# Two more raw-weight places for the first own products, with the first pair's keys in the stage buffer, the caches asked earlier and the own rows' parts made earlier

## The chip, the cores and the metric

The kernel runs on the 8 cores of one Trainium2 chip, one program, with no exchange between the cores. Core c computes the last 128 of its first 128*(c+1) prompt tokens (the tokens before them are carried because scans and attention need them, and are padded with zeros to 1024) and the 4 new tokens of sample c. The metric is the device time of the slowest core in microseconds (us). Before the change the median of three runs is 692.08 us (691.57 to 693.62).

## The reference, cut to what matters

```python
h = rms_norm(x, norm_pre_mix); proj = h @ w_in
xa, u, q, k, v, gates = split(proj)
ya = rglru(conv4(xa))        # r, i = sigmoid(block-diagonal products); a = exp(-8 softplus(-lam) r)
                             # h_t = a_t h_(t-1) + sqrt(1 - a_t^2) i_t xc_t
yb = glu(gelu(s5(u)))        # complex diagonal state space, 32 groups
yc = dilated_window_attention(q, k, v, caches)   # 12 heads of 64, windows (128,1), (512,4), (2048,16)
g = sigmoid(gates)
merged = g0*(ya @ w_proj_a) + g1*(yb @ w_proj_b) + g2*(yc @ w_proj_c)
x = x + rms_norm(merged @ w_out)
x = x + rms_norm(relu(rms_norm(x) @ mlp_w1)^2 @ mlp_w2)
```

Keys, values, the convolution's last inputs and the states are outputs too.

## The kernel before, in words

The weights are one stream of 148 tiles of 128 columns (512 KB each in float32). Tiles 0 to 21 are **the tape**: u (4), xa (6), and k and v of six head pairs (12), each multiplied with all 1028 tokens. From tile 22 on, the products are over the core's 132 **own** tokens alone: six q tiles (22 to 27), 24 gate tiles (28 to 51), then GLU, the three projections, `out`, `up` and `down`. Own product number e is written `("own", e)`; e = 0 to 5 are q, e = 6 and 7 the first two gates. These first eight (`EARLY`) are multiplied straight from the raw float32 tile (`whole_product`, L1768). From e = 8 on the weight is first split into a high part (ScalarE, `weight_high`, L757) and a low part (VectorE, `weight_low`, L1102), and the operand `h_own` is needed in parts as well: they are made by the step `h_parts` (ScalarE L803 and L804, VectorE L1409).

**One list sets the order of every engine.** `PROG` is a list of items; each engine runs through the same list and does its share of each item, in that order, waiting where the share has a wait. Around the end of the tape the list reads (r is the recurrence gate, i the input gate of one of six tiles of the RG-LRU):

- tile 20, third quarter: `gate_i 3`; fourth: `gated 3`, `root 3`; tile 21, second quarter: `scan 3`
- tile 21, fourth quarter: `gate_r 4`, `conv 5`
- own 0; own 1, `gate_i 4`, `tape_end`; own 2, `gate_r 5`, `gated 4`, `root 4`; own 3
- own 4, `gate_i 5`, `scan 4`; own 5, `gated 5`, `root 5`, `lru_end`, `h_parts`; own 6, `q_spread`; own 7, `scan 5`, `far`; own 8; own 9, `s_new`, `scores 0`, ...

An RG-LRU tile m goes: `conv` (VectorE), `gate_r` and `gate_i` (TensorE L1727 and L1736 into banks 6 and 7, then tanh on ScalarE L904, L796, L798, and tanh and exp L913, L914), `gated` (VectorE L1367, L1369), `root` (ScalarE L918, L919), `scan` (VectorE, six instructions ending with the scan L1382 and two copies). `gate_i m` may overwrite banks 6 and 7 once ScalarE has read `gate_r m`, and the other way round.

**SyncE (SP) issues the weight loads and the stores.** At the first quarter of tile n it asks for weight n + 3 (`weight`, L543), and at the last quarter it stores tile n - 1 (`store`, L550); at the last quarter of tile 21 it stores tile 20 and then tile 21 too. `store(n)` first waits until VectorE has scaled tile n (`scaled`). VectorE scales tile 21 (`tape_scaled`, L1276 and L1278) only at own 0, that is behind `conv 5`. In the own part `weights_due` asks for the weights whose raw place is free. A place is free once its tile was split, or for an unsplit tile once its product was made. There are four places (`w_raw`), used round robin (`raw_slot`): 22 goes to place 2, 23 to 3, 24 to 0, 25 to 1, 26 to 2, and so on. Weights 22, 23 and 24 are asked for at tiles 19, 20 and 21; 25 at own 0.

**GpSimd (POOL) issues other loads.** `cache_load` brings one tile of keys and one of the values' cache: number 0 at `s5_end`, number n + 1 at `root n`. At `tape_end` it waits for the last stores, loads the new keys and values, keys and values of head pair 1 into `stage` (the buffer of the tape's stores, now free), three tables and the S5 output. At `lru_end` it waits until the sixth scan is over (`lru_h`), since the pair buffer `kv0` shares bytes with the second scan buffer `lb1`, and loads head pair 0 into `kv0`, and a mask. At `far` it copies the strided keys of pair 0 (`far_keys`, L704), which TensorE needs for `scores 0` (L1810, L1813).

The region S of the on-chip memory ends with `yg` (S5 outputs until they are stored), and later holds `tail_hi` (the high part of every third gate weight from tile 32 on).

Of the kernel before, what the change touches and what calls it, by code (L numbers as in the profile page):

```python
# [22 lines left out]
P = 128  # L23
D = 1024
KD = D // P
T = 1024
# [11 lines left out]
L = 8  # L38
# [20 lines left out]
T_U, T_XA = S5W // P, LRU // P  # L59
TAPE = [("u", n) for n in range(T_U)] + [("xa", n) for n in range(T_XA)] + [x for w in range(HP) for x in (("k", w), ("v", w))]  # L60
NTAPE = len(TAPE)
# [47 lines left out]

RAW, RAW_S, RAW_H, RAW_E = 4, 1, 5, 5
TAPE_SLOTS, GATE_SLOTS, LATE_SLOTS = (0, 1), (0, 1, 2), (0, 1, 3, 4, 5, 6)
HL_S = 4
SUMS = 3
SQ_RING = 4


MIDDLE_RAW = [*range(RAW), *range(RAW + RAW_S + RAW_H, RAW + RAW_S + RAW_H + RAW_E), RAW]


def raw_slot(i):
    if i < I_GLU:
        return i % RAW
    return (i - I_OUT) % (RAW + RAW_S + RAW_H) if i >= I_OUT else MIDDLE_RAW[(i - I_GLU) % len(MIDDLE_RAW)]


# [93 lines left out]
def _late(e, *names):  # L221
    LATE.setdefault(e, []).extend((x, 0) if isinstance(x, str) else x for x in names)


_late(1, "tape_end")
_late(EARLY - 3, "lru_end", "h_parts")
_late(EARLY - 2, "q_spread")
_late(EARLY - 1, "far")
_late(EARLY + 1, "s_new", ("scores", 0), ("exp", 0), ("vT", 0))
# [50 lines left out]
def hybrid_layer(nc, t):  # L280
    v, s, pe, gp = nc.vector, nc.scalar, nc.tensor, nc.gpsimd
    with ExitStack() as ctx:
# [3 lines left out]
        def sems(name, n):  # L286
            return [sem(f"{name}{i}") for i in range(n)]
# [123 lines left out]
        kv0 = at("S", "kv0", [P, 2, T])  # L411
        assert used["S"] <= 80256
        lb = [lb0, at("S", "lb1", [P, NL], off=LB1_AT)]
        tail_hi = at("S", "tail_hi", [P, KD, P], F32R, 80256)
        kv = [kv0[:], stage[:, :, 0:T]]

        z = at("S", "z", [P, K_B, M], off=0)
        og = at("S", "og", [P, KD, M], off=0)
# [24 lines left out]
        def raw(i):  # L443

            x = raw_slot(i)
            if x >= RAW + RAW_S + RAW_H:
                return raw_e[:, x - RAW - RAW_S - RAW_H]
            return w_raw[:, x] if x < RAW else raw_s[:, x - RAW] if x < RAW + RAW_S else raw_h[:, x - RAW - RAW_S]
# [11 lines left out]
        ps = ctx.enter_context(nc.psum_tensor("ps", [P, 8, 512], F32))  # L460


        w_in = sems("w_in", RAW + RAW_S + RAW_H + RAW_E)
        w_half, w_used = sem("w_half"), sem("w_used")
        low_weight = sem("low_weight")
        gains_in, const_in, s5_par_in = sem("gains_in"), sem("const_in"), sem("s5_par_in")
# [68 lines left out]
        @block.sync  # L535
        def _(sy):
            def weight(i):

                last = last_user(raw_slot, i)
                if last is not None:  # L540
                    (parts_made if split(last) else tile_read)(sy, last)
                cols = P * TILE_K.get(i, KD)
                sy.dma_start(raw(i)[:, 0:cols], t["w"][i][:, 0:cols]).then_inc(w_in[raw_slot(i)], 16)  # L543

            def store(n):

                kind, m = TAPE[n]
                sy.wait_ge(scaled, n + 1)
                to = t["u_d"][m * P:(m + 1) * P] if kind == "u" else t["keep"][KEEP_ROW[kind] + m]
                sy.dma_start(to, stage[:, n % 2]).then_inc(stored[n % 2], 16)  # L550

            def tape_stored(n):

                sy.wait_ge(stored[n % 2], 16 * (n // 2 + 1))
                if n:
                    sy.wait_ge(stored[(n - 1) % 2], 16 * ((n - 1) // 2 + 1))

            def u_load(c):
                j0, nj = S5_JS[c]
                wait(sy, s5_out, c - 1)  # L560
                for tau in range(L):
                    sy.dma_start(uch[tau * GC:(tau + 1) * GC, c % 2, 0:2 * nj, 1:C + 1],
                                 t["u_d"][:, tau * C:(tau + 1) * C].rearrange("(g c) k -> c g k", c=GC)[:, 2 * j0:2 * (j0 + nj)]
                                 ).then_inc(ug_in[c % 2], 16)

            sy.dma_start(gains[:], t["gains"]).then_inc(gains_in, 16)
            for k in range(KD):
                sy.dma_start(x_raw[:, k], t["x"][:, k]).then_inc(x_in[k], 16)
                if k == 0:
                    weight(0)  # L570
                if k == 2:
                    for dst, name in ((s5_in, "s5_par"), (bc_in, "s5_bc"), (s5_d, "s5_d"), (s0, "s0")):
                        sy.dma_start(dst[:], t[name]).then_inc(s5_par_in, 16)
                if k == 4:
                    weight(1)
            for dst, name in ((ones, "ones"), (ident, "ident"), (glu_b, "glu_b"), (lam, "lam"), (lru_w, "lru_w"), (lru_par, "lru_par"),
                              (lru_cs, "lru_cs"), (reset, "reset")):
                sy.dma_start(dst[:], t[name]).then_inc(const_in, 16)
            weight(2)

            def u_ready():
                tape_stored(T_U - 1)
                sy.wait_ge(us_zero, 1)
                new = t["u_d"][:, T:N].rearrange("(g c) n -> c g n", c=GC)
                for a in range(2):
                    for tau in range(TS):
                        row = (a * TS + tau) * GC
                        sy.dma_start(us[row:row + GC, a], new[:, :, tau], allow_slow_non_contiguous=True).then_inc(us_in, 16)
                for c in range(2):
                    u_load(c)  # L590

            asked = NTAPE + RAW - 2

            def weights_due(at):
                nonlocal asked
                while asked + 1 < I_GLU + RAW and slot_due(asked + 1, at):
                    asked += 1
                    weight(asked)

            for item in PROG:  # L600
                name, n = item[:2]
                if name == "tile" and item[2] == 0:
                    weight(n + RAW - 1)
                elif name == "tile" and item[2] == 3:
                    if n:
                        store(n - 1)
                    if n == T_U:
                        u_ready()
                    if n == NTAPE - 1:
                        store(n)  # L610
                elif name == "taps":
                    sy.wait_ge(s5_kpad, n + 1)
                    wait(sy, s5_out, n - 1)
                    for tau in range(L):
                        off = (L - 1 - tau) * GC
                        nj = S5_JS[n][1]
                        sy.dma_start(toep[tau * GC:(tau + 1) * GC, n % 2, 0:2 * nj], kpad[:, 0:2 * nj, off:off + P]).then_inc(toep_in[n % 2], 16)
                elif name == "out" and n + 2 < S5_N:
                    u_load(n + 2)
                elif name == "own" and LAST_TILE[n] < I_GLU:  # L620
                    weights_due(LAST_TILE[n])
                elif name == "pv":
                    if n > 1:

                        sy.wait_ge(sa_pv, 1)
                        for x in range(n - 2, RAW_E if n == HP - 1 else n - 1):
                            weight(I_GLU + RAW + x)
                elif name == "late_loads":
                    sy.wait_ge(lru_h, T_XA)
                    sy.dma_start(t["ya"], ya[:]).then_inc(ya_out, 16)  # L630

                    sy.wait_ge(low_made["h"], len(K_PAIRS))
                    sy.wait_ge(whole_made["h"], len(K_PAIRS))
                    sy.wait_ge(own_mm, EARLY)
                    sy.dma_start(x_own[:], t["x"][:, :, F0:N]).then_inc(x_own_in, 16)
                    for i in range(I_GLU + RAW + RAW_E, NSTREAM):
                        if i == I_GLU + RAW + RAW_E:

                            sy.wait_ge(at_pv, HP)
                        if i == I_OUT + RAW + RAW_S:  # L640

                            sy.wait_ge(merged_n, 2 * KD)
                        weight(i)
            for half, ks in enumerate(K_HALVES):
                sy.wait_ge(y_made, half + 1)
                sy.dma_start(t["y"][:, ks], ogy[:, ks]).then_inc(y_stored, 16)
            sy.wait_ge(y_stored, 32)
            sy.wait_ge(ya_out, 16)
            sy.wait_ge(st_out, 32)
# [3 lines left out]
        def _(pool):  # L653
# [54 lines left out]
            for item in PROG:  # L708
# [14 lines left out]
                elif name == "root":  # L723
                    if n + 2 < T_XA:
                        lru_load(n + 2)
                    cache_load(n + 1)
                elif name == "tape_end":
                    pool.wait_ge(mm_done, NTAPE)
                    tape_stored(NTAPE - 1)
                    for x, row in enumerate((R_K, R_V)):  # L730
                        pool.dma_start(kvn[:, x], t["keep"][row:row + HP, :, T:N].rearrange("h p n -> p h n")).then_inc(new_in, 16)
                    pair_load(1)
                    for dst, table in ((bias, "bias"), (sbias, "sbias"), (tsel, "tsel")):
                        pool.dma_start(dst[:], t[table]).then_inc(tab_in, 16)
                    pool.wait_ge(y_out, 16 * L)
# [1 line left out]
                elif name == "lru_end":  # L737

                    pool.wait_ge(lru_h, T_XA)
                    pool.wait_ge(lru_mm, 2 * T_XA)  # L740
                    pair_load(0)
                    pool.dma_start(omask[:], t["omask"]).then_inc(omask_in, 16)


# [1343 lines left out]
```

## Time and profile before

| | |
|---|---|
| median of the runs | 692.08 us (691.57 to 693.62) |
| the profiled execution | 691.41 us |
| its span, core 2 (slowest) | 689.3 us |
| spans of the eight cores | 676.1 to 689.3 us |
| mean granted TensorE clock, core 2 | 0.937 |
| TensorE busy | 606.6 us, 88% |
| VectorE busy | 485.7 us, 70% |
| ScalarE busy | 295.4 us, 43% |
| GpSimd busy | 42.5 us, 6% |
| moved by DMA | 115.45 MB, 167 GB/s |

The span is from the first to the last instruction of the slowest core; the execution's own time is 2.1 us longer. "L12" in a row is line 12 of the kernel. A row of the timeline gives start, duration, engine, line, operation, what it writes and reads, and in brackets how long the engine stood idle before it and what ended that. The chain of waits is the work that ended last, followed back from the last instruction. The page gives its shares as TensorE 56%, VectorE 23%, issue 8%, ScalarE 6%, DMA 6%.

### The profile page before, as it was taken

The numbers are of one execution on the slowest core, as the hardware profiler recorded it, in microseconds if no ns is written. First come the engines' busy times: TensorE is split into PE (matmuls) and PEld (weight loads), VectorE is DVE, ScalarE is ACT, GpSimd is POOL, SyncE is SP. The second block draws the span as 40 slices with busy tenths as digits, with TensorE's granted clock in tenths as the row PEclk, the third lists the DMA queues.
The fourth block names the chain that finished last, engine by engine and source line by source line (L and its number), as shares of the span: only waits on it lengthen the run. The fifth ranks groups of instructions, "written<-read, shape, count | busy, mean of one in ns | idle before, by whom it ended". The sixth has DMA issues, their size and how long they took to land.

```text
span 689.3 us, 12198 instructions; the slowest of 8 cores (676.1 to 689.3 us)
## 1 busy us (share of the span) xinstructions
PE 606.6 (88%) x4846; PEld 553.6 (80%) x4846; DVE 485.7 (70%) x1021; ACT 295.4 (43%) x504; POOL 42.5 (6%) x64
## 2 busy tenths in 40 slices
PE   2799999969999999999967369999999679887995
PEld 2699999869899998898946237679999678776995
DVE  2889999898878637677874815445625569999883
ACT  4730101111111203866667525436513566776771
POOL 0000000000000011222103021120000000000000
PEclk9999999987898999999987669999999999998998
DMA  8706274423332445545449552633894969889940
GB/s 230 256 22 138 58 147 115 86 54 70 92 72 86 112 129 172 146 133 135 122 140 315 176 207 94 212 125 128 270 288 152 313 252 334 254 285 292 290 164 32
DMA packets 47352, 115.45 MB, mean 167 GB/s; under 512 B 10896, under 2 KB 20432, under 8 KB 47296
## 3 DMA queue, kind: packets, MB, share of 16 engines
q1 hardware_dynamic: 42816, 98.55, 47.1%
q0 software_dynamic: 4480, 16.12, 8.0%
q8 instruction: 39, 0.64, 0.4%
q14 instruction: 17, 0.14, 0.1%
HBM read 99.72 MB, written 12.84 MB: 163 GB/s over the span
## 4 chain that ended last, share of the span: by engine, by line
PE 56%; DVE 23%; issue 8%; ACT 6%; DMA 6%; SPq 1%; POOL 0%; DVEq 0%; ACTq 0%; POOLq 0%
PE ps L1626 22%; PE ps L1792 8%; PE ps L1768 7%; PE ps L1797 4%; DVE xc L1010 3%; DMA x_raw<-in_x 2%; PE ps L1853 2%; DVE xc L1382 2%; PE ps L1897 2%; DVE sums L1428 2%; PE ps L1716 1%; DVE ext_lo L1102 1%; DMA raw_h<-in_w 1%; PE ps L1876 1%; DVE hid_hl L1409 1%
## 5 line engine op out<-in xcount | busy, mean ns | idle before, releaser
L1626 PE MATMUL ps<-xg_hi,w_hi 128*128 128x344 f32 x528 | 119.8, 336 | 18.3 <-DVE w_lo L1102 12.9
L1626 PE MATMUL ps<-xg_lo,w_hi 128*128 128x344 f32 x528 | 115.7, 329 | 0.0
L1626 PE MATMUL ps<-xg_hi,w_lo 128*128 128x344 f32 x528 | 114.9, 327 | 0.0
L1626 PEld LDWEIGHTS ps<-xg_hi,w_hi 128*128 128x128 f32 x528 | 90.6, 197 | 27.7 <-DVE w_lo L1102 13.2
L1626 PEld LDWEIGHTS ps<-xg_lo,w_hi 128*128 128x128 f32 x528 | 92.3, 196 | 0.0
L1626 PEld LDWEIGHTS ps<-xg_hi,w_lo 128*128 128x128 f32 x528 | 91.8, 195 | 0.0
L757 ACT ACTIVATE w_hi<-w_raw 128x1024 fp32r<-128x1024 f32 x45 | 47.2, 1051 | 68.1 <-PE ps L1626 67.6
L1428 DVE TENSOR_REDUCE sums<-ps 128x132 f32<-128x264 f32 x64 | 27.5, 429 | 30.2 <-PE ps L1797 29.9
L1792 PE MATMUL ps<-h_hl,w_hi 128*128 128x264 f32 x200 | 31.3, 300 | 7.7 <-DVE w L1102 7.7
L1102 DVE TENSOR_TENSOR w_lo<-w_raw,w_hi 128x1024 fp32r<-128x1024 f32 x22 | 26.8, 1220 | 11.5 <-ACT w_hi L757 11.5
L894 ACT ACTIVATE yg<-ps 128x102 f32<-128x102 f32 (+1 forms) x6 | 1.5, 249 | 76.9 <-PE ps L1716 76.9
L1102 DVE TENSOR_TENSOR w<-w_raw,w_hi 128x1024 bf16<-128x1024 f32 x23 | 28.2, 1231 | 8.6 <-ACT w_hi L757 8.5
L1792 PEld LDWEIGHTS ps<-h_hl,w_hi 128*128 128x128 f32 x200 | 26.5, 194 | 9.4 <-issue 9.3
L1792 PE MATMUL ps<-hid_hl,ext_hi 128*128 128x264 f32 x176 | 28.3, 306 | 0.3 <-issue 0.2
L1102 DVE TENSOR_TENSOR ext_lo<-raw_h,ext_hi 128x1024 bf16<-128x1024 f32 x21 | 25.2, 1218 | 2.4 <-ACT ext_hi L757 2.4
L1102 DVE TENSOR_TENSOR ext_lo<-w_raw,ext_hi 128x1024 bf16<-128x1024 f32 x18 | 21.9, 1220 | 6.8 <-ACT ext_hi L757 6.8
L1768 PEld LDWEIGHTS ps<-h_own,w_raw 128*128 128x128 f32 x128 | 17.1, 214 | 10.8 <-issue 10.8
L1792 PE MATMUL ps<-h_hl,ext_hi 128*128 128x264 f32 x144 | 21.8, 293 | 4.1 <-DVE ext_lo L1102 4.1
L1792 PEld LDWEIGHTS ps<-hid_hl,ext_hi 128*128 128x128 f32 x176 | 24.2, 201 | 0.6 <-DVE ext_lo L1102 0.3
L757 ACT ACTIVATE ext_hi<-raw_h 128x1024 fp32r<-128x1024 f32 x21 | 21.9, 1052 | 4.8 <-PE ps L1797 2.4
L1768 PE MATMUL ps<-h_own,w_raw 128*128 128x132 f32 x128 | 18.1, 306 | 6.5 <-DMA w_raw<-in_w 6.5
L1010 DVE SCALAR_TENSOR_TENSOR xc<-lx,lru_par,xc 128x1031 f32<-128x1031 f32 x18 | 23.3, 1294 | 0.6
(338 smaller groups left out, 1172.3 us busy)
## 6 DMA issues: line engine op xcount, KB each, us to landing
w_raw<-in_w SPq DMA_DIRECT2D x86, 512.0 KB, 5.6
raw_h<-in_w SPq DMA_DIRECT2D x35, 512.0 KB, 5.9
out_keep<-stage SPq DMA_DIRECT2D x18, 514.0 KB, 5.5
x_raw<-in_x SPq DMA_DIRECT2D x8, 514.0 KB, 11.0
raw_s<-in_w SPq DMA_DIRECT2D x7, 512.0 KB, 6.2
lx<-out_keep POOLq DMA_DIRECT2D x6, 512.0 KB, 4.4
stage<-out_keep POOLq DMA_DIRECT2D x6, 512.0 KB, 5.6
kv<-out_keep POOLq DMA_DIRECT2D x6, 512.0 KB, 4.3
```

The source lines that it names most:

```text
L757: s.activation(flat(parts_of(i)[0])[:, 0:cols], raw(i)[:, 0:cols], ACT.Copy).then_inc(w_half, 1)
L1010: step(v.scalar_tensor_tensor(out=out, in0=a, scalar=x, in1=b, op0=op, op1=op2))
L1102: v.tensor_tensor(lo, raw(i)[:, 0:cols], hi.bitcast(F32), ALU.subtract).then_inc(low_weight, 1)
L1382: step(v.tensor_tensor_scan(out=x[:], data0=a[:], data1=b[:], initial=0.0, op0=ALU.mult, op1=ALU.add))
L1409: v.tensor_tensor(to, source, hi.bitcast(F32), ALU.subtract).then_inc(low_made[name], 1)
L1428: v.tensor_reduce(sums[:, e % SUMS], got, AXIS.X, ALU.add).then_inc(own_sum, 1)
L1626: mm = pe.matmul(set_piece(b, q), w[:, b, k], x[:, k, piece], start=(k == 0 and part == 0), stop=(k == KD - 1 and part == 2))
L1768: mm = pe.matmul(ps[:, BANK[e], 0:M], w[:, w0 + k], WHOLE[kind][:, k], start=(k == 0), stop=(k == kts - 1))
L1792: pe.matmul(ps[:, BANK[e], 0:2 * M], w_h[:, w0 + k], hl[:, KD * x + k].rearrange("p a n -> p (a n)"), start=(x == 0 and k == 0), stop=False)
L1797: mm = pe.matmul(ps[:, BANK[e], 0:M], w_l[:, w0 + k], whole[:, KD * x + k], start=False, stop=(x == len(parts) - 1 and k == kts - 1))
L1853: mm = pe.matmul(out[:, cols], vn[0:k, 4 * c + x, rows], pt[0:k, a, P * (2 + c) + RQ * x:P * (2 + c) + RQ * x + RQ], start=False, stop=(c ...
L1897: mm = pe.matmul(ps[0:HQ, 6 + half, 0:AW // 2], pts[0:m, j], vc[:, j, cols] if j < KT else vnew[:, half], start=(j == 0), stop=(j == KT))
```

## The change

Two places `raw_x` of 4 KB per partition are laid at the end of region S, over the S5 outputs and later under `tail_hi`. Weights 22 and 23 go there; the following weights move two places back in the ring, so that 24, 25, 26 and 27 use places 2, 3, 0 and 1. SP asks for 24, 25 and 26 at tiles 19, 20 and 21 in place of 22, 23 and 24. It asks for 22 and 23 at the item `gate_r 4`, after waits for the S5 outputs' stores. `h_parts` moves from own 5 to own 2, behind `root 4` in the list. `cache_load` is called twice at `root 0`, `root 1` and `root 2` in place of once at every root. Pair 0 (with pairs 2 and 4) goes to `stage` and is loaded at `tape_end`; pair 1 (with 3 and 5) goes to `kv0` and is loaded at `lru_end`.

```diff
-RAW, RAW_S, RAW_H, RAW_E = 4, 1, 5, 5
+RAW, RAW_S, RAW_H, RAW_E, RAW_X = 4, 1, 5, 5, 2
...
 def raw_slot(i):
+    if i < NTAPE:
+        return i % RAW
+    if i < NTAPE + RAW_X:
+        return RAW + RAW_S + RAW_H + RAW_E + i - NTAPE
     if i < I_GLU:
-        return i % RAW
+        return (i - RAW_X) % RAW
...
-_late(EARLY - 3, "lru_end", "h_parts")
+_late(2, "h_parts")
+_late(EARLY - 3, "lru_end")
...
+        raw_x = at("S", "raw_x", [P, RAW_X, KD * P], off=SIZE["S"] - 4 * RAW_X * KD * P)
...
-        kv = [kv0[:], stage[:, :, 0:T]]
+        kv = [stage[:, :, 0:T], kv0[:]]
...
-            asked = NTAPE + RAW - 2
+            asked = NTAPE + RAW_X + RAW - 2
...
                 if name == "tile" and item[2] == 0:
-                    weight(n + RAW - 1)
+                    weight(n + RAW - 1 + (RAW_X if n + RAW > NTAPE else 0))
...
+                elif name == "gate_r" and n == L // 2:
+
+                    sy.wait_ge(y_out, 16 * L)
+                    sy.wait_ge(st_out, 32)
+                    for x in range(RAW_X):
+                        weight(NTAPE + x)
...
                 elif name == "root":
                     if n + 2 < T_XA:
                         lru_load(n + 2)
-                    cache_load(n + 1)
+                    if n < T_XA // 2:
+                        cache_load(2 * n + 1)
+                        cache_load(2 * n + 2)
...
-                    pair_load(1)
+                    pair_load(0)
...
                     pool.wait_ge(lru_h, T_XA)
                     pool.wait_ge(lru_mm, 2 * T_XA)
-                    pair_load(0)
+                    pair_load(1)
```

`L // 2` is 4, so the new branch of SP is taken at `gate_r 4`.

## Rows read from the trace of the kernel before

**Rows 1.** The spans and granted clocks of the cores: the slowest core.

```profile
core 2: 689.3 us, clock 0.937
```

**Rows 2.** Busy us of each engine by stretch (instructions), granted clock, DMA share, GB/s.

```profile
250.00:330.00 80.00, 78.26 (x516) 70.98 (x514) 54.71 (x68) 44.74 (x55) 16.10 (x28) 1.00 0.55 151
...
356.00:363.00 7.00, 2.91 (x12) 1.24 (x12) 2.49 (x3) 4.28 (x10) 1.22 (x2) 0.52 0.74 210
...
420.00:500.00 80.00, 78.97 (x792) 64.60 (x791) 42.35 (x81) 43.22 (x87) 10.97 (x10) 1.00 0.55 179
```

**Rows 3.** The chain of waits from 350 us: start, us, what.

```profile
356.24 0.34 SPq L550
...
356.62 6.80 DMA w_raw<-in_w
...
363.55 5.28 PE ps L1768 x32
368.83 1.06 PE ps L1727 x8
...
393.93 0.53 POOL kv L679
394.45 5.10 DMA kv<-out_keep
...
399.63 1.80 POOL far_k L704
...
401.67 1.22 PE ps L1810 x4
```

**Rows 4.** The timeline of TensorE alone: start, us, work, idle time before it.

```profile
346.86 3.87 PE L1768 MATMUL ps<-h_own,w_raw 128*128 128x132 f32 x32
...
351.68 2.07 PE L1768 MATMUL ps<-h_own,w_raw 128*128 128x132 f32 x16
```

**Rows 5.** SP's own timeline, then the landing of weights asked near 357 us.

```profile
341.63 14.95 SPq L550 DMA_DIRECT2D out_keep<-stage  x2
...
DMA to landing us min/median/max: 6.8/7.2/7.6
```

**Rows 6.** The timeline of all engines, 354 to 394 us.

```profile
356.13 1.22 DVE L1367 SCALAR_TENSOR_TENSOR xc<-lx,xc 128x1031 f32<-128x1031 f32 x1
...
359.34 0.27 ACT L904 ACTIVATE la<-ps,lru_half 128x7 f32<-128x7 f32 x1 [2.67 <-PE ps L1727]
...
361.75 1.06 ACT L918 ACTIVATE la<-la 128x1031 f32<-128x1031 f32 x1
...
362.82 1.28 ACT L919 ACT_TABLE_LOAD   x1
...
365.21 1.23 DVE L1010 SCALAR_TENSOR_TENSOR lb<-la,lb 128x1031 f32<-128x1031 f32 x1 [6.72 <-ACT lb L919]
...
369.92 0.69 ACT L796 ACTIVATE lx<-ps,lru_half 128x512 f32<-128x512 f32 x1 [1.21 <-PE ps L1727]
...
372.03 1.25 ACT L913 ACTIVATE lb<-la,lru_k 128x1031 f32<-128x1031 f32 x1
...
374.46 0.26 ACT L815 ACTIVATE q_sb<-ps 128x128 f32<-128x128 f32 x1
374.58 1.23 DVE L1369 SCALAR_TENSOR_TENSOR la<-la,lb 128x1031 f32<-128x1031 f32 x1 [1.32 <-ACT la L914]
...
379.18 0.41 ACT L803 ACTIVATE h_hl<-h_own 128x264 fp32r<-128x264 f32 x1
...
381.68 1.04 ACT L757 ACTIVATE w_hi<-w_raw 128x1024 fp32r<-128x1024 f32 x1
...
382.75 1.23 DVE L1102 TENSOR_TENSOR w<-w_raw,w_hi 128x1024 bf16<-128x1024 f32 x1 [0.83 <-ACT w_hi L757]
...
386.79 1.23 DVE L1102 TENSOR_TENSOR w<-w_raw,w_hi 128x1024 bf16<-128x1024 f32 x1
387.93 1.23 DVE L1010 SCALAR_TENSOR_TENSOR lb<-la,lb 128x1031 f32<-128x1031 f32 x1
```

More of the change, by code:

```diff
@@ L116 @@
 SQ_RING = 4
-MIDDLE_RAW = [*range(RAW), *range(RAW + RAW_S + RAW_H, RAW + RAW_S + RAW_H + RAW_E), RAW]
+MIDDLE_RAW = [*((x - RAW_X) % RAW for x in range(RAW)), *range(RAW + RAW_S + RAW_H, RAW + RAW_S + RAW_H + RAW_E), RAW]
 def raw_slot(i):
+    if i < NTAPE:
+        return i % RAW
+    if i < NTAPE + RAW_X:
+        return RAW + RAW_S + RAW_H + RAW_E + i - NTAPE
     if i < I_GLU:
-        return i % RAW
+        return (i - RAW_X) % RAW
     return (i - I_OUT) % (RAW + RAW_S + RAW_H) if i >= I_OUT else MIDDLE_RAW[(i - I_GLU) % len(MIDDLE_RAW)]
@@ L413, in hybrid_layer @@
         lb = [lb0, at("S", "lb1", [P, NL], off=LB1_AT)]
+        raw_x = at("S", "raw_x", [P, RAW_X, KD * P], off=SIZE["S"] - 4 * RAW_X * KD * P)
+        assert LB1_AT + 4 * NL <= SIZE["S"] - 4 * RAW_X * KD * P
         tail_hi = at("S", "tail_hi", [P, KD, P], F32R, 80256)
-        kv = [kv0[:], stage[:, :, 0:T]]
+        kv = [stage[:, :, 0:T], kv0[:]]
         z = at("S", "z", [P, K_B, M], off=0)
@@ L445, in raw @@
             x = raw_slot(i)
+            if x >= RAW + RAW_S + RAW_H + RAW_E:
+                return raw_x[:, x - RAW - RAW_S - RAW_H - RAW_E]
             if x >= RAW + RAW_S + RAW_H:
@@ L460, in hybrid_layer @@
         ps = ctx.enter_context(nc.psum_tensor("ps", [P, 8, 512], F32))
-        w_in = sems("w_in", RAW + RAW_S + RAW_H + RAW_E)
+        w_in = sems("w_in", RAW + RAW_S + RAW_H + RAW_E + RAW_X)
         w_half, w_used = sem("w_half"), sem("w_used")
```

## The prediction

> **What bounds the kernel now.** I read the spans first: core 2 is the slowest, 689.3 us [rows 1]. The profiled execution took 691.41 us, 0.67 below the median of the runs, 692.08; I work on the first and add 0.67 at the end. The busy table by stretches came next: TensorE is busy 78.3 of 80 us before 330 us and 79.0 of 80 from 420 to 500 us, but 2.9 of 7 at a granted clock of 0.52 around 360 us [rows 2]. So the seam between tape and own part is where time can be won or lost, and what follows it is bound by TensorE and starts later by whatever the seam loses.
>
> The chain of waits through the seam [rows 3] shows two transfers. SP issues a store at 356.24, then a weight at 356.62; TensorE goes on when it lands, at 363.55. At the end POOL asks for pair 0 at 393.93, waits 5.1 us for it, copies its far keys (399.63), and `scores 0` starts at 401.67. Between them lies the chain of the last two RG-LRU tiles, which I follow in the timeline of all engines [rows 6].
>
> TensorE alone shows what it does ahead of the first wait: q0 and q1 at 346.86 (32 instructions, 16 a product), then the input gate of tile 4, then q2 at 351.68 [rows 4]. All three weights had been asked for during the tape.
>
> **The loads of 22 and 23.** This decides. In the new code they stand at `gate_r 4`, which follows the last quarter of tile 21 in the list, and in that quarter SP stores tiles 20 and 21. The store of tile 21 waits for VectorE's scaling, which is behind `conv 5`. SP's own timeline: its two stores of this stretch span 341.63 to 356.58, the second being the one at 356.24 [rows 3, 5]. SP takes things in order, so weight 22 is asked for at about 356.6, exactly where weight 25 is now, and 23 behind it. But q0 could start at 346.86 [rows 4]. The waits for `y_out` and `st_out` add nothing: their transfers were issued with tiles 15 to 20, tens of us earlier. Neither does a raw place: `raw_x` has had no user.
>
> Weights asked there landed 6.8 and 7.6 us after their issue [rows 5], and the two products that waited began at 363.55 and took 5.28 us in place of the 3.87 of [rows 4] (slow clock, second landing). I give q0 and q1 the same: 363.55 to 368.83. Then comes what q0 and q1 hold up: the input gate of tile 4, at 368.83, where today the input gate of tile 5 stands [rows 3].
>
> **The chain behind it**, all with durations of [rows 6]:
> - ScalarE reads the input gate of tile 4 at 369.92 as it now does that of tile 5; its tanh ends at 372.00 and tanh and exp of `lb` and `la` at 374.58.
> - VectorE's `gated 4` thus begins at 372.0; it now does at 356.13. That is 15.9 us late.
> - ScalarE: q1's copy 0.4 (L815 and its small second part), 375.0; `gate_r 5`, 359.34 to 361.75 now, 2.4: 377.4. `gated 4` is over by then (374.58 + 1.23). `root 4`, 361.75 to 365.2, 3.4: 380.8.
> - `h_parts`, now behind `root 4`: 379.18 to 381.68, 2.5: 383.3; its last low part on VectorE some 0.2 later, 383.5. VectorE has these in front of `scan 4`.
> - ScalarE: copies of q2 and q3, 0.8; table load 1.28; tanh of `gate_i 5` 2.1; `lb`, `la` 2.5: about 390.0.
> - VectorE: `scan 4` takes 5.7 (as `scan 5`, from 387.93 to POOL's issue at 393.93 less 0.3): 389.2. `gated 5`: two of 1.23, the second not before 390.4: 391.7.
> - `root 5` 3.4: 395.1. High part of weight 30 1.07 (381.68 to 382.75): 396.2. Low part, `q_spread` and the next low part: 382.75 to 387.93, 5.2: 401.4. `scan 5` 5.7: 407.1. It ends at 393.6 now, so the scans end 13.5 us later.
>
> TensorE's own work of this stretch (q2, `gate_r 5`, q3, q4, some 9 us from 369.9) and the weights behind it (28 is free once q2 is done at about 372; weight 30 is needed at 395) stay hidden beside ScalarE.
>
> **h_parts sooner** is worth nothing here. It leaves the path behind `root 5` (2.5 us) and enters it behind `root 4`, as the late gates make ScalarE the engine of the path. Bounds: -2.5 (hidden in a stall of ScalarE) and +0.5 (VectorE's scan held by the lows as well). I take 0; it stands in the chain above on the side where the list puts it.
>
> **Pair 0 in `stage`** is a true gain. It is asked for at `tape_end`, near 363 us, far ahead of need. At the end of `scan 5` POOL still issues pair 1 and the mask (0.3 + 1.05 + 0.55 = 1.9), then copies at once. Now the copy begins 6.0 us after the scan (393.6 to 399.63): gain 4.1 us. It cannot exceed the 5.1 us of the transfer in [rows 3], nor fall below 0. Pair 1 is asked for when pair 0 is now, and is needed some 10 us later, behind the first copy and TensorE's sample scores.
>
> **Caches sooner.** Three roots issue four loads in place of two. No row shows this. The stretch before 330 has a DMA share of 0.55 and TensorE never starves in it [rows 2], and the scan input of the next tile is issued ahead of them on POOL: I take 0, with +1.7 as the upper end: the first of the two weights in the crowd near 357 landed in 6.8 us and pair 0 in a quieter moment in 5.1 [rows 3, 5], and 1.7 is what a crowd can then cost one transfer on the path. Below nothing: the same megabyte is missing from the crowd behind 363 us, which could bring a landing forward by up to 2 us.
>
> **Sum**: scans +13.5, pair 0 -4.1, the rest 0: +9.4 us, `scores 0` at about 411.1 instead of 401.67. As TensorE is then full (79.0 of 80) nothing gives this back. 691.41 + 9.4 + 0.67 = **701.5 us**. Its bounds: landing -2 or +1 us, ScalarE's steps overlapping better or worse by 2, caches -2 or +1.7.
>
> **A rule on ScalarE.** The table load before the root lasts 1.28 us, starts 0.01 after the copy before it, and root and first scan instruction follow without a gap (364.1 + 1.06 = 365.2 [rows 6]). The Trainium skill, "ScalarE: Activation LUTs", section "What ACT_TABLE_LOAD costs", gives 1.28 us for the load and another 1.38 us of drain for each switch of set. The trace agrees with the load and shows no drain of that size; by the page two more switches on my path would make 2.8 us more, about 704.
>
> **The rivals.**
> 1. *The loads come in time* (the other side). If SP got past the store of tile 21 by 346 us, q0 to q4 would run without a wait. `h_parts` would then run on ScalarE behind `root 4` at 365.2, and `gate_i 5` (two copies, load, tanh 2.1: 4.2) would be ready at 371.9 against 372.0 now: the transfer's gain is eaten by `h_parts`. What is left is its 2.5 us off the end of the chain and 4.1 for pair 0, -6.6: 685.5 us. It decides if SP's store is issued before the tape's last product ends; it is issued 10 us after [rows 4, 5]. Against it stands the list itself.
> 2. *Part of the loss is hidden.* A landing in 5.1 us as pair 0 has it [rows 3], h_parts in ScalarE's stalls (-2.5), a thinner DMA crowd: together -5 of the 9.4: 696.5. For it: three independent cushions. Against: each stands on an engine that the list makes serial here.
> 3. *The clock makes it dearer.* TensorE idles 16.7 us (346.9 to 363.5) where it now has 8 us of work in the middle, and the granted clock is already 0.52 around 360 [rows 2]. If q2 to q4 and the gates run at 1.2 GHz (5.8 us of products and 2 of gates doubled, of which a third reaches ScalarE's path), and the second idle stretch before `scores 0` does the same to the first products behind it (1.5): +4, 705.5.
> 4. *A table switch costs its row twice*, from the section named above: in my terms two more loads of 1.28 on the path [rows 6], +2.6: 704.1. The rows speak against it.
>
> **Chances.** Forecast 0.60 (its own range 698.5 to 704), dearer by the clock 0.17, by table switches 0.02, loss part hidden 0.12, loads in time 0.05, and 0.04 that ends within the noise because two of my terms are wrong at once. What this kernel's measurement can tell from no change is 0.3%, 2.1 us, that is 690.0 to 694.2. Of the hidden case 0.02 falls in it. So faster 0.05, same 0.06, slower 0.89. The range 696.0 to 706.0 leaves out the two mild cases and the end of the dear one.
>
> **What would show it.** In the changed profile: a gap of about 16 us on TensorE before q0, ended by a DMA into `raw_x`; two loads into `raw_x` issued after the store near 356 us; `gated 4` near 372; the last scan's end near 407; POOL's copy of far keys about 2 us behind it; `scores 0` near 411. The prediction is wrong if q0 starts near 347, or if `scores 0` starts before 405.

## The result

| | before | changed |
|---|---|---|
| ratio to before, first occasion (95% interval) | 1 | 1.0155 (1.0125 to 1.0184) |
| ratio to before, second occasion | 1 | 1.0152 (1.0126 to 1.0178) |
| median of the runs beside it, second occasion | 692.0 us | 702.8 us |
| span of the slowest core in the profile | 689.3 us (core 2) | 698.5 us (core 1) |
| mean of the eight cores' spans | 682.9 us | 693.7 us |

The kernel became slower by 1.5%: 1.0155 times 691.9 is 702.6 us, 10.7 us more than before, where 701.5 was forecast. On the first occasion the changed kernel's plain median was 714.9 us, because three of its four executions were disturbed (707.0 to 742.7); all ratios and ranges of times here and below are of undisturbed executions. The profile read here is the one of the second occasion.

The changed kernel's chain of waits through the seam (start, us, what; core 1), the counterpart of [rows 3]:

```profile
354.24 0.34 SPq L559
...
354.68 6.53 DMA raw_x<-in_w
...
361.34 5.70 PE ps L1785 x32
...
378.74 0.31 ACT h_hl L820
...
405.16 1.06 POOL kv L694 x2
...
406.84 1.81 POOL far_k L719
...
408.89 1.22 PE ps L1827 x4
```

The transfer that now ends TensorE's wait goes to `raw_x` and is followed by q0 and q1, where in [rows 3] it went to `w_raw` and was followed by q3 and q4. The parts of the own rows at 378.7, and at the end POOL copies the far keys with no transfer ahead of it. SP's own timeline (the counterpart of [rows 5]) and the landing of its two loads:

```profile
339.63 14.95 SPq L559 DMA_DIRECT2D out_keep<-stage  x2
354.68 1.20 SPq L552 DMA_DIRECT2D raw_x<-in_w  x2
355.92 43.68 SPq L552 DMA_DIRECT2D w_raw<-in_w  x9
```

```profile
DMA to landing us min/median/max: 6.5/7.4/8.3
```

The second of the two stores is at 354.24, and both loads of `raw_x` stand behind it. TensorE alone, against [rows 4] (start, us, work, idle time before it):

```profile
343.83 1.09 PE L1744 MATMUL ps<-xc,lru_w 64*64 64x512 f32 x8
361.34 5.70 PE L1785 MATMUL ps<-h_own,raw_x 128*128 128x132 f32 x32 [16.42 <-DMA raw_x<-in_w]
...
367.99 2.07 PE L1785 MATMUL ps<-h_own,w_raw 128*128 128x132 f32 x16
...
371.37 3.87 PE L1785 MATMUL ps<-h_own,w_raw 128*128 128x132 f32 x32
```

It finishes the recurrence gate of tile 4 at 344.9 and has nothing for 16.4 us. On all eight cores a transfer into `raw_x` ends this wait, of 14.9 to 17.2 us. ScalarE and VectorE behind it, against [rows 6]:

```profile
370.24 1.23 DVE L1384 SCALAR_TENSOR_TENSOR xc<-lx,xc 128x1031 f32<-128x1031 f32 x1 [16.03 <-ACT lx L815]
...
375.31 1.06 ACT L935 ACTIVATE la<-la 128x1031 f32<-128x1031 f32 x1
...
376.38 1.28 ACT L936 ACT_TABLE_LOAD   x1
...
377.67 1.06 ACT L936 ACTIVATE lb<-lb 128x1031 f32<-128x1031 f32 x1
378.64 0.41 ACT L820 ACTIVATE h_hl<-h_own 128x264 fp32r<-128x264 f32 x1
...
404.63 0.16 DVE L1401 COPY ya<-xc 128x4 f32<-128x4 f32 x1
```

`gated 4` starts at 370.2, after 16.0 us without work on VectorE; the last scan's copy ends at 404.8.

To add up over eight cores I take five marks on each core (first or last start of a line), average them, and form differences. "Seam" is from SP's store of tile 21 to the end of the last scan, "keys" from there to `scores 0`, "out" from the last sum of `merged` to ScalarE's first copy of an `out` product from `sums`, which belongs to the third product (its very first copy comes 2.3 to 2.4 us sooner in every kernel). One profiled execution each, us:

| kernel | store of tile 21 at | seam | keys | out | mean span |
|---|---|---|---|---|---|
| before | 352.6 | 37.2 | 8.4 | 12.1 | 682.9 |
| changed (`after_again`) | 351.8 | 50.2 | 4.1 | 15.0 | 693.7 |
| `only_x` | 352.8 | 50.1 | 8.7 | 14.3 | 698.8 |
| `only_pair` | 351.9 | 37.1 | 4.1 | 12.2 | 679.4 |
| `only_h` | 352.5 | 35.9 | 9.2 | 11.8 | 684.3 |
| `only_caches` | 352.1 | 37.1 | 8.8 | 12.1 | 684.8 |
| `x_early` | 351.0 | 34.4 | 4.1 | 14.7 | 677.8 |
| `after_rot` | 353.2 | 50.1 | 4.1 | 12.6 | 695.1 |
| `x_early_rot` | 352.1 | 34.7 | 4.1 | 12.5 | 679.3 |
| `x_early_2` | 350.9 | 34.3 | 4.1 | 14.9 | 680.0 |
| `x_early_h5` | 352.7 | 34.5 | 4.1 | 15.0 | 681.6 |
| `x_early_rot_2` | 350.7 | 34.3 | 4.1 | 12.1 | 676.3 |
| `best_h1` | 352.4 | 32.4 | 4.1 | 12.6 | 676.6 |

Changed minus before: seam +13.0, keys -4.3, out +2.9, and the store itself 0.8 sooner. That is +10.8, by which the mean span grew too. The 2.9 us at `out` were not in the forecast.

The store's own time goes from 350.7 to 353.2 without regard to the edit, so a column is safer than the mean span. The table also mixes chips. The stretch that has no column, from `scores 0` to the last sum of `merged`, takes 133.3 us before, 133.5 in the changed kernel and 133.5 to 134.7 in the three others timed on its chip, but 135.3 to 136.6 in the eight kernels of the other two chips, whatever their edit. I read this as a difference of chips; no profile of the kernel before was taken there, so it is not shown. The mean spans of those eight should be compared among themselves only.

### The profile page after: what moved, and what is told of

The parts are those of the page before. It is cut to its first block, busy times and chain, and to the rows that moved or that the text cites. A ratio compares the mean times of both kernels' runs of the same rounds, so it can differ in the third digit from the quotient of the medians.

```text
span 705.0 us, 12199 instructions; the slowest of 8 cores (688.9 to 705.0 us)
## 1 busy us (share of the span) xinstructions
PE 609.3 (86%) x4846; PEld 556.0 (79%) x4846; DVE 487.6 (69%) x1021; ACT 295.4 (42%) x504; POOL 42.5 (6%) x64
## 4 chain that ended last, share of the span: by engine, by line
PE 50%; DVE 27%; issue 8%; ACT 6%; DMA 6%; SPq 1%; POOL 1%; DVEq 0%; ACTq 0%; POOLq 0%
PE ps L1643 18%; PE ps L1809 8%; PE ps L1785 7%; PE ps L1814 4%; DVE xc L1027 3%; DVE xc L1399 2%; DMA x_raw<-in_x 2%; PE ps L1870 2%; DMA raw_h<-in_w 2%; PE ps L1914 2%; DVE sums L1445 1%; DVE ext_lo L1119 1%; PE ps L1893 1%; DVE hid_hl L1426 1%; DVE w_lo L1119 1%
## 5 line engine op out<-in xcount | busy, mean ns | idle before, releaser
L1643 PE MATMUL ps<-xg_hi,w_hi 128*128 128x344 f32 x528 | 118.3, 333 | 19.6 <-DVE w_lo L1119 12.9
L1643 PE MATMUL ps<-xg_lo,w_hi 128*128 128x344 f32 x528 | 113.8, 325 | 0.0
L1643 PE MATMUL ps<-xg_hi,w_lo 128*128 128x344 f32 x528 | 112.7, 322 | 0.0
L1643 PEld LDWEIGHTS ps<-xg_hi,w_hi 128*128 128x128 f32 x528 | 88.8, 193 | 30.1 <-DVE w_lo L1119 13.2
L1643 PEld LDWEIGHTS ps<-xg_lo,w_hi 128*128 128x128 f32 x528 | 90.8, 193 | 0.0
L1643 PEld LDWEIGHTS ps<-xg_hi,w_lo 128*128 128x128 f32 x528 | 89.8, 191 | 0.0
L1119 DVE TENSOR_TENSOR w<-w_raw,w_hi 128x1024 bf16<-128x1024 f32 x23 | 30.1, 1314 | 12.2 <-ACT w_hi L774 12.0
L774 ACT ACTIVATE ext_hi<-w_raw 128x1024 fp32r<-128x1024 f32 x18 | 19.0, 1053 | 12.4 <-DMA w_raw<-in_w 6.8
L1384 DVE SCALAR_TENSOR_TENSOR xc<-lx,xc 128x1031 f32<-128x1031 f32 x6 | 7.4, 1232 | 23.5 <-ACT lx L815 22.8
```

The lines of the kernel that those rows point to most:

```text
L774: s.activation(flat(parts_of(i)[0])[:, 0:cols], raw(i)[:, 0:cols], ACT.Copy).then_inc(w_half, 1)
L1119: v.tensor_tensor(lo, raw(i)[:, 0:cols], hi.bitcast(F32), ALU.subtract).then_inc(low_weight, 1)
L1384: step.start(v.scalar_tensor_tensor(out=x[:], in0=li_[m % 2], scalar=1.0, in1=x[:], op0=ALU.add, op1=ALU.mult))
L1643: mm = pe.matmul(set_piece(b, q), w[:, b, k], x[:, k, piece], start=(k == 0 and part == 0), stop=(k == KD - 1 and part == 2))
```

## The experiments

Four kernels ran beside the kernel before on each of three chips.

**after_again**: the changed kernel, unedited.

> The changed kernel as it is, as the reference for the others. Both theories: about 702 us, 10 above the kernel before. Theory A (SP asks for weights 22 and 23 behind the store of tile 21): q0 starts about 5 to 7 us after that store on every core. Rival B (the loss is from DMA crowding by caches and pair 0 asked sooner): would show as longer landings, over 8 us, for the weights asked there.

Measured: 1.0152 (1.0126 to 1.0178), 702.8 us. q0 starts 5.6 to 7.9 us after the store, by core. On core 1 the loads landed 6.5 and 8.3 us after issue, against 6.8 and 7.6 in [rows 5]. The first, which ends the wait, is no later than the one before, so crowding is not what delays q0; the issue is. The second is over the rival's 8 us, but q0 and q1 together take only 0.4 us longer than in [rows 3], and `only_x` below, without the moved caches and pair 0, has the same seam.

**x_early**: the two loads ahead of the stores.

```diff
                 if name == "tile" and item[2] == 0:
                     weight(n + RAW - 1 + (RAW_X if n + RAW > NTAPE else 0))
+                    if n == NTAPE - 1:
+                        sy.wait_ge(y_out, 16 * L)
+                        sy.wait_ge(st_out, 32)
+                        for x in range(RAW_X):
+                            weight(NTAPE + x)
...
-                elif name == "gate_r" and n == L // 2:
...
```

> The changed kernel, with SP's two loads into the new places moved from the item gate_r 4 to the first quarter of tile 21, that is ahead of the stores of tiles 20 and 21. Theory A: q0 starts right behind the tape, near 347 us, and the whole gains what the other parts give: -6.6 us against before, 685 us. Rival B (crowding): still 700 us or more. Rival C (the loads only matter in part, h_parts in front of gate_i 5 eats the rest): 688 to 692.

Measured: 0.9895 (0.9877 to 0.9914), 684.7 us, and with the same edit on another chip (`x_early_2`, below) 0.9919. Both rivals lie outside the first interval (683.5 to 686.1 us). So one position in SP's list separates 10 us of loss from 6 to 7 us of gain. SP's timeline in `x_early_2` (core 1), and TensorE's:

```profile
334.56 0.81 SPq L552 DMA_DIRECT2D raw_x<-in_w  x2
338.29 14.95 SPq L559 DMA_DIRECT2D out_keep<-stage  x2
353.28 47.00 SPq L552 DMA_DIRECT2D w_raw<-in_w  x12
```

```profile
342.49 1.09 PE L1743 MATMUL ps<-xc,lru_w 64*64 64x512 f32 x8
343.50 3.87 PE L1784 MATMUL ps<-h_own,raw_x 128*128 128x132 f32 x32
...
348.32 2.07 PE L1784 MATMUL ps<-h_own,w_raw 128*128 128x132 f32 x16
```

The loads of `raw_x` are asked for at 334.56, the stores come behind, and q0 follows the recurrence gate at 343.5 without an idle time.

**only_pair**: of the change only the places of the pairs.

```diff
-        kv = [kv0[:], stage[:, :, 0:T]]
+        kv = [stage[:, :, 0:T], kv0[:]]
...
-                    pair_load(1)
+                    pair_load(0)
...
-                    pair_load(0)
+                    pair_load(1)
```

> The kernel before with one part of the change: pair 0 into the stage buffer at tape_end, pair 1 into kv0 at lru_end. Theory A: POOL copies the far keys 2 us behind the last scan in place of 6, so -4.1 us, 687.8. Rival: scores 0 then waits for something else (tables, VectorE), gain under 1.5 us.

Measured: 0.9917 (0.989 to 0.9945), 687.3 us, -5.7 with an interval from -3.8 to -7.6. Keys go from 8.4 to 4.1; seam and "out" stay within 0.1.

**only_x**: of the change only the two places, asked for at `gate_r 4`, with the turned ring that comes with them; the other three parts as before.

```diff
 (the changed kernel, with)
-_late(2, "h_parts")
-_late(EARLY - 3, "lru_end")
+_late(EARLY - 3, "lru_end", "h_parts")
...
-        kv = [stage[:, :, 0:T], kv0[:]]
+        kv = [kv0[:], stage[:, :, 0:T]]
...
-                    if n < T_XA // 2:
-                        cache_load(2 * n + 1)
-                        cache_load(2 * n + 2)
+                    cache_load(n + 1)
```

> The kernel before with one part of the change: the two new places, asked for at gate_r 4 as in the changed kernel; h_parts, pair 0 and caches as before. Theory A: the scans end 13 us later, and pair 0's transfer still stands behind them: 705 us. Rival B (caches and pair 0 make the loss): about 692.

Measured: 1.0258 (1.023 to 1.0286), 709.9 us, 5 above what I expected. The seam is 50.1, as in the changed kernel, and pair 0's transfer is back (chain of waits):

```profile
359.87 6.12 DMA raw_x<-in_w
...
410.08 0.53 POOL kv L693
410.60 5.70 DMA kv<-out_keep
...
416.37 1.79 POOL far_k L718
```

Where did 5 us come from? 2.2 of them stand at `out` (14.3 against 12.1), which led to the next two kernels. The mean span is 15.9 above before, and +12.9 +0.3 +2.2 +0.2 (the store) makes 15.6; the ratio speaks of the slowest core and says 17.9. The remaining 2 us lie between the mean of the cores and the slowest one and were not traced.

**after_rot**: the changed kernel, with the ring behind tile 76 turned like the one ahead of it.

```diff
-    return (i - I_OUT) % (RAW + RAW_S + RAW_H) if i >= I_OUT else MIDDLE_RAW[...]
+    if i < I_OUT:
+        return MIDDLE_RAW[(i - I_GLU) % len(MIDDLE_RAW)]
+    x = (i - I_OUT) % (RAW + RAW_S + RAW_H)
+    return (x - RAW_X) % RAW if x < RAW else x
```

> The changed kernel, with one more edit: from the weight of out 0 on, the four old places are used in the order 2, 3, 0, 1 as before them, so that weight 76 again takes the place of c 4's weight and not of c 6's. Theory D (the changed kernel lost 2 to 3 us late, since the rotated ring asks for the first weight of out two c products later): c 7 to the first out copy 12 us again in place of 15, 700 us in all. Rival (that wait is crowding by chance): unchanged, 702.5.

Measured: 1.0115 (1.0065 to 1.0164), 700.9 us. "Out" is 12.6 in place of 15.0 (12.1 before). The interval overlaps that of the changed kernel, so the place is shown and the amount is not.

**x_early_rot**: both edits at once.

> The kernel with the early loads of 22 and 23, with the late ring rotated as in after_rot. Theory D: 682 us, 10 below the kernel before, the sum of what its parts give. Rival: 684.7, as without the rotation.

Measured: 0.9889 (0.9838 to 0.9939), 685.3 us and not the 682 expected, on another chip than `x_early` and with a kernel before that scattered from 690.5 to 700.0 us. "Out" is 12.5, but the ratio is inconclusive beside 0.9895; both were therefore timed again on one chip, below.

**only_h**: of the change only the place of `h_parts`.

```diff
-_late(EARLY - 3, "lru_end", "h_parts")
+_late(2, "h_parts")
+_late(EARLY - 3, "lru_end")
```

> The kernel before with one part of the change: h_parts at own 2 behind root 4. By my chain ScalarE has a stall there while TensorE waits for weight 25, and 2.5 us leave the path behind root 5: 689.6 us. Rival (VectorE's scan 4, now behind the low parts, passes the delay on): 691 to 693.

Measured: 0.9965 (0.9928 to 1.0001), 691.7 us beside 693.5. An interval from no gain to 5 us of gain holds both the 2.3 expected and the rival's 1 or less, so the time decides nothing. The seam is 1.3 shorter, not 2.5, and 0.8 of that is lost in "keys". The chain of waits of its slowest core (core 2) says what took the rest of the seam:

```profile
368.09 11.42 DMA w_raw<-in_w
...
379.53 1.06 ACT w_hi L758
```

Before, ScalarE came to weight 30 behind `h_parts` and found it there (381.68 in [rows 6], nothing idle ahead of it). Now it is there sooner and waits for a raw weight in a ring of four places. On all eight cores the next split weight waits as well, 1.9 to 3.2 us, and in the kernel before none of the two waits on any core. At this place the raw weights end the wait, and not VectorE's `scan 4`, the rival's reason.

**only_caches**: of the change only the caches.

```diff
-                    cache_load(n + 1)
+                    if n < T_XA // 2:
+                        cache_load(2 * n + 1)
+                        cache_load(2 * n + 2)
```

> The kernel before with one part of the change: two cache tiles at each of roots 0 to 2, none later. My term: 0, 691.9 us. Rival: the thinner crowd behind 363 us brings weights 25 to 28 up to 2 us sooner, 690; or crowding under the tape costs up to 1.7 us.

Measured: 0.9993 (0.996 to 1.0027). Seam 37.1, keys 8.8, out 12.1: nothing beyond 0.4 us, on either side.

**x_early_2** and **x_early_rot_2**: the pair timed again, on one chip.

> The kernel with the early loads of 22 and 23, timed again beside the next three on one chip: 1.1% below the kernel before. It is their reference.

> As x_early_2, with the late ring rotated. Theory D: 2.5 us below x_early_2, and 2.5 us less between c 7 and out 0. Rival (the wait for the first weight of out goes, but the weights behind it are as late as before and take it back at up and down): out 0 comes 2.5 us sooner, the whole moves by less than 1 us.

Measured: 0.9919 (0.9891 to 0.9948) and 0.9865 (0.9828 to 0.9902); 688.6 us (686.7 to 690.6) and 684.6 us (684.4 to 686.9). The first is 0.8% below before, where 1.1% was expected. The rotation is worth 4.0 us here, where 2.5 was expected: five of its six executions are below the lowest of `x_early_2`. 2.9 of it are in "out"; the rest was not traced. The rival fell: nothing was taken back behind. The chain of waits between the last c product and the first copies of `out`, in before (core 2), in the changed kernel (core 1) and in `x_early_rot_2` (core 2):

```profile
514.97 20.04 PE ps L1768 x178
...
535.02 0.33 SPq L543
...
535.40 0.44 SPq L543
...
535.88 9.82 DMA raw_h<-in_w
```

```profile
514.96 27.88 PE ps L1785 x241
...
542.86 0.33 SPq L552
...
543.23 0.43 SPq L552
...
543.70 0.43 SPq L552
...
544.17 0.44 SPq L552
...
544.66 10.85 DMA raw_h<-in_w
```

```profile
529.63 0.33 SPq L555
...
530.00 0.43 SPq L555
...
530.47 9.15 DMA raw_h<-in_w
```

What ends the wait is the transfer of the sixth weight of `out` (tile 81, the first into `raw_h`), for which SP first has to pass those of 76 to 80. With the old ring, 76 to 78 use places that c 4 to c 6 gave back, and only tile 79 is left to ask for when the last c product ends: SP issues 79, 80 and then 81, 0.9 us behind it. In the changed kernel place 1 belongs to c 7, so weight 77 waits for the last product, and 77, 78, 79 and 80 are ahead of 81: four issues, 1.8 us, and a transfer that shares the queue with four others: 10.9 us against 9.8. The two earlier weights of the same ring come late too, and out 0 starts later (TensorE stood 3.0 us ahead of it in the changed kernel and 3.6 in `x_early`, against 0.6 before). Tile 81 has a wait of its own in the program, for the last sum of `merged`; in the changed kernel that sum is over at 543.5, 1.2 us ahead of the issue, so the ring holds it and not the sum.

**best_h1**: as `x_early_rot_2`, with `h_parts` one product sooner.

```diff
-_late(1, "tape_end")
-_late(2, "h_parts")
+_late(1, "tape_end", "h_parts")
```

> As x_early_rot_2, with h_parts at own 1 in place of own 2, that is ahead of gate_r 5: ScalarE has a stall of 2.7 us there, in which it waits for VectorE's scaling of tile 21. Theory E (h_parts costs nothing only in a stall of ScalarE, and the last two RG-LRU tiles are bound by ScalarE and VectorE by turns): the last scan ends 2.5 us sooner than in x_early_rot_2, and so does the whole. Rival (raw weight 30 or 31 lands too late for it): under 1 us.

Measured: 0.9827 (0.9787 to 0.9868), 682.7 us. By the ratio it beats the kernel before by 12 us. Against `x_early_rot_2` it is 1.8 us lower, with ranges that overlap (680.2 to 685.5 against 684.4 to 686.9), and the mean spans are equal; the seam is 1.9 shorter on the mean of the cores. In these two executions the store came 1.7 us later in `best_h1`, which hides the seam's gain in the means. So the direction of the seam is shown (1.9, where 2.5 was expected) and the gain of the whole is not settled. The timeline of its slowest core (core 0), and the transfer ahead of it in its chain of waits:

```profile
336.29 10.44 DMA raw_x<-in_w
...
346.86 2.04 PE ps L1786 x16
```

```profile
349.98 0.69 ACT L814 ACTIVATE lx<-ps,lru_half 128x512 f32<-128x512 f32 x1 [3.63 <-PE ps L1745]
...
354.52 0.41 ACT L821 ACTIVATE h_hl<-h_own 128x264 fp32r<-128x264 f32 x1
...
357.19 1.23 DVE L1385 SCALAR_TENSOR_TENSOR xc<-lx,xc 128x1031 f32<-128x1031 f32 x1
...
363.10 1.23 DVE L1028 SCALAR_TENSOR_TENSOR lb<-la,lb 128x1031 f32<-128x1031 f32 x1 [3.54 <-ACT lb L937]
```

Here the second `raw_x` weight took 10.4 us to land, the input gate of tile 4 came at 350.0, and `h_parts` at 354.5 reached beyond the stall meant to hold it: `gated 4` started at 357.2, behind the low parts and 3.5 us after the store. That is not this core's alone: on core 2, whose weights were in time, it starts 2.8 us after the store, and in `x_early_rot_2` 0.1 us ahead of the store (core 0). The move thus pays with a later `gated 4` and still gains on every core: the seam is 32.2 to 32.9 us here against 33.7 to 35.1.

**x_early_h5**: as `x_early_2`, with `h_parts` where the kernel before has it (the diff of `only_h` in reverse).

> As x_early_2, with h_parts back at own 5 behind root 5. My account says that moving it to own 2 is worth nothing in this kernel (it leaves the path behind root 5 and enters it behind root 4): within 1 us of x_early_2. Rival: 2.5 us slower than x_early_2.

Measured: 0.9925 (0.9898 to 0.9953), 688.3 us against 688.6. The seam is 34.5 against 34.3. The move to own 2 is worth nothing here.

## Why the prediction came out where it did

The forecast was 701.5 us and the measured one is 702.6, inside the range. Its steps:

- *Loads of 22 and 23 behind the store of tile 21*: right, and shown by taking them away (`x_early`) and by having them alone (`only_x`). q0 begins 7.1 us after the store's issue (354.24 to 361.34), forecast 7.3.
- *The chain behind it*: 13.5 forecast, 13.0 measured on the mean of the cores; the error is half a microsecond. On core 1 the steps follow in the order and with the lengths given: `gated 4` 16.0 us after the store, `h_parts` from 378.6, scans over 50.6 us after the store (forecast 407.1 less 356.24, 50.9).
- *h_parts sooner, 0*: right for this kernel (seam of 50.2 with it and 50.1 without, `only_x`; 34.3 and 34.5 with early loads). In the kernel before, 1.3 and not the 2.5 of my expectation, as the raw weights then end the wait.
- *Pair 0 in stage, -4.1*: measured -4.3.
- *Caches, 0*: measured 0 (ratio 0.9993).
- *"The rest 0"*: **this step failed.** The change also turns the order of the four old places by two, for the gate weights and, in a line that the diff ahead leaves out (`(x - RAW_X) % RAW` in place of `x` for the first four of `MIDDLE_RAW`), for GLU and the three projections, but not behind tile 76. I followed the ring as far as weight 30 and gave what comes later nothing. That stretch costs 2.9 us more on the mean of the cores, and undoing the turn was worth 4.0 us of the whole where it could be timed alone.

That the time was so near is in part luck. With the missed 2.9 the sum would have said 704.4. Against it stand a seam 0.5 shorter, keys 0.2 shorter and, in the profiled executions, 0.8 from a store that came sooner, which no step of mine had.

The statement that TensorE "is then full and nothing gives this back" was right up to the last c product (133.3 us from `scores 0` to the last sum before, 133.5 now) and wrong as a statement on the whole: behind it a new wait was made.

Of the rivals, the first (loads in time) is `x_early`. Its 685.5 us met 684.7 (686.3 by the ratio of `x_early_2`), again with errors inside: the seam and the keys together gave 7.1 us where I had 6.6, the ring took 2.6 back that I did not have, and the store came 1.6 sooner. The third (the clock makes it dearer) fell: q0 and q1 took 5.70 us for 32 instructions, as in [rows 3] 5.28, and q2 (2.07) and q3 and q4 (3.87) are at the length of [rows 4]. The lower clock does show later, in the first two gates (5.54 us for 32 instructions at 381.5), but there TensorE next waits for VectorE, until 395.4; and the granted clock from 350 to 400 us is 0.70 against 0.73 before. That rival also misread its rows: between 346.86 and 363.55 TensorE works 10.0 us before the change, not 8. The fourth (a table switch costs its row twice) fell too: the load at 376.38 begins 0.01 after the copy before it and the root follows 1.29 after the load's start. The Trainium skill, "ScalarE: Activation LUTs", section "What ACT_TABLE_LOAD costs", has a drain of 1.38 us in each switch; the trace shows the load's 1.28 and none of that size, here as before. The second (part of the loss hidden) showed next to nothing at its three places: the landing was 6.5 us and not 5.1, `h_parts` stood on the path (378.7 above), and the seam with the caches as before (`only_x`) is the same.

## What to carry to other kernels

A prefetch is worth what its place in the issuing queue allows: before giving it a new buffer, read on the queue's own timeline what it has to pass, here a store that waits for VectorE. When the size or order of a ring of buffers changes, follow the ring to the end of the stream and ask at each change of stage whose place the first weight inherits; a turn by two places was worth 4 us at the far end of the kernel. A step moved off a path gains only what the next wait leaves: `h_parts` takes 2.5 us, and moving it gave 1.3 us of seam in the kernel before, none in the changed kernel or with early loads, and 1.9 us one product sooner.

## What the runs showed of the hardware

VectorE's low part of a weight takes 1.22 us, but 2.96 us where POOL's copy of the far keys begins just behind it. It happens on all eight cores of all nine kernels here with pair 0 in `stage`, as the copy now meets the low parts (timeline of all engines, core 3 of `x_early`):

```profile
383.84 1.22 DVE L1118 TENSOR_TENSOR w<-w_raw,tail_hi 128x1024 bf16<-128x1024 f32 x1
...
385.32 2.97 DVE L1118 TENSOR_TENSOR w<-w_raw,w_hi 128x1024 bf16<-128x1024 f32 x1
385.39 1.80 POOL L718 TENSOR_TENSOR far_k<-stage,ones 128x768 f32<-128x768 f32 x1
...
407.24 1.23 DVE L1118 TENSOR_TENSOR w<-w_raw,tail_hi 128x1024 bf16<-128x1024 f32 x1 [0.89 <-ACT tail_hi L773]
...
408.15 2.04 POOL L718 TENSOR_TENSOR far_k<-stage,ones 128x768 f32<-128x768 f32 x1 [14.40 <-PE ps L1829]
...
409.78 1.49 DVE L1118 TENSOR_TENSOR w<-w_raw,w_hi 128x1024 bf16<-128x1024 f32 x1 [0.97 <-ACT w_hi L773]
```

At 385.3 the two overlap and VectorE's instruction lasts 1.7 us longer, nearly the whole of POOL's 1.80; by the rows VectorE is the first of the two, by 0.07 us. Later POOL's copy begins 0.3 us before a low part ends (408.47) and takes 2.04, and the next low part begins 0.4 us before that copy ends and takes 1.49: there the one that starts later is longer, by 0.2 to 0.3. Which of the two gives way is thus not settled by these rows. In the kernel before the first copy came when VectorE was idle, so the forecast had nothing of it. In the changed kernel it costs nothing that the rows show: the low part ends at 409.7 (core 1), and VectorE's next work on the scores waits for TensorE until 411.2. The Trainium skill, "GPSIMD Engine Reference", section "Specifications", says that GpSimd shares its interfaces to the on-chip memory with VectorE and contends with instructions that have two inputs there. The low part has two (the raw weight and its high part), and the rows agree.
